# The latents' merge and output projection in plain fp32 instead of high and low parts

**Trace summary.** One profiled execution on the slowest core, in us unless ns is written; L12 is line 12 of the kernel. 1 busy time (PEld: TensorE's weight loads), 2 busy tenths in 40 slices (PEclk: granted clock), 3 DMA queues, 4 the chain that ended last, 5 costly groups with the idle time before them and its releaser, 6 DMA issues. The chain is left out here.

```text
span 5094.5 us, 43662 instructions
## 1 busy us (share of the span) xinstructions
PE 4028.3 (79%) x13059; PEld 2047.3 (40%) x13059; DVE 2945.2 (58%) x6592; ACT 1314.6 (26%) x2679; POOL 2843.7 (56%) x2611
## 2 busy tenths in 40 slices
PE   7889678898788888788777977889877777776776
PEld 4675346653333333244324543565322222222222
DVE  1127997716555565565543699772556555655644
ACT  2433234511122232233111332451211111111111
POOL 0001665305767776777773066540477777777774
PEclk9999789899999999999999988899999999999999
DMA  6663988737999999999996298882599999999997
GB/s 227 199 186 126 327 321 286 241 95 277 381 397 376 400 396 371 366 400 406 407 390 226 84 337 305 304 268 86 200 366 367 370 393 381 375 382 365 369 392 288
DMA packets 699356, 1583.47 MB, mean 311 GB/s; under 512 B 52344, under 2 KB 368752, under 8 KB 698736
## 3 DMA queue, kind: packets, MB, share of 16 engines
q0 software_dynamic: 370656, 1346.63, 69.5%
q1 hardware_dynamic: 323856, 229.86, 14.4%
q10 hardware_dynamic: 4608, 4.20, 0.2%
HBM read 1575.78 MB, written 4.72 MB: 310 GB/s over the span
## 5 line engine op out<-in xcount | busy, mean ns | idle before, releaser
L657 PE MATMUL pair<-vbuf_lat,diag 128*128 128x512 f32 x4096 | 2024.7, 623 | 705.0 <-DMA vbuf_lat<-in_expert_v,idx_lat 679.3
L657 PEld LDWEIGHTS pair<-vbuf_lat,diag 128*128 128x128 f32 x4096 | 716.1, 192 | 1952.2 <-DMA vbuf_lat<-in_expert_v,idx_lat 1092.8
L636 POOL DMA_INDIRECT vbuf_lat<-in_expert_v,idx_lat x1024 | 1160.2, 1133 | 404.0 <-issue 203.8
L1731 DVE CUSTOM_DVE_ANT_0 ubuf_lat<-hT,ubuf_lat 128x1024 f32<-128x1024 f32 x768 | 935.2, 1224 | 722.9 <-DMA ubuf_lat<-in_expert_u,idx_lat 720.5
L629 POOL DMA_INDIRECT ubuf_lat<-in_expert_u,idx_lat x1024 | 1071.4, 1046 | 418.5 <-issue 234.4
L629 POOL DMA_INDIRECT ubuf_ctx<-in_expert_u,idx_ctx x256 | 289.1, 1129 | 564.7 <-DVE araw L1731 289.9
L1120 ACT ACTIVATE diag<-cst,coef 128x128 f32<-128x128 f32 x1024 | 326.8, 389 | 1064.5 <-DVE coef L1737 1060.6
L657 PE MATMUL pair<-hT,slot 128*128 128x512 f32 (+1 forms) x2048 | 580.7, 444 | 15.0 <-DVE hT L1450 14.9
L1731 DVE CUSTOM_DVE_ANT_0 ubuf_lat<-xnat,ubuf_lat 128x1024 f32<-128x1024 f32 x256 | 311.7, 1224 | 257.8 <-DMA ubuf_lat<-in_expert_u,idx_lat 256.8
L657 PEld LDWEIGHTS pair<-hT,slot 128*128 128x128 f32 x2048 | 322.5, 199 | 257.4 <-issue 254.6
L1120 ACT ACT_TABLE_LOAD x313 | 401.6, 1283 | 77.6 <-DVE mT_lat L1617 50.4
(11 more groups left out here) (319 smaller groups left out, 4024.8 us busy)
## 6 DMA issues: line engine op xcount, KB each, us to landing
slot<-in_w_mod SPq DMA_DIRECT2D x48, 1024.0 KB, 7.7
wraw<-in_w_in SPq DMA_DIRECT2D x80, 512.0 KB, 5.2
slot<-in_w_in SPq DMA_DIRECT2D x32, 1024.0 KB, 7.0
slot<-in_w_query SPq DMA_DIRECT2D x32, 1024.0 KB, 5.3
slot<-in_w_in SPq DMA_DIRECT2D x32, 512.0 KB, 4.9
wraw<-in_w_gla_out SPq DMA_DIRECT2D x32, 512.0 KB, 8.6
wraw<-in_w_out SPq DMA_DIRECT2D x32, 512.0 KB, 5.0
ubuf_lat<-in_expert_u,idx_lat POOLq DMA_INDIRECT x1024, 6.5
```

The lines of the kernel that those rows point to most:

```text
L636: pool.indirect_dma_start(peer[s].v[n % ring_v][:, :], None, v_rows, bass.IndirectOffsetOnAxis(ap=index[:, p // PICKS, p % PICKS:p % PICKS ...
L657: return pe.matmul(out, lhsT, rhs, start=first, stop=last)
L1731: v.tensor_tensor_reduce(rows_of, x, rows_of, 1.0, 0.0, ALU.mult, ALU.add, araw[n % 3][:, p % GS:p % GS + 1]).then_inc(s_dot, 1)
```

**Timings so far.**

| what | value |
|---|---|
| time, median of 3 runs | 5125.47 us (5105.1 to 5128.31) |
| the profiled execution's own time | 5096.34 us |
| its span | 5094.5 us |
| TensorE busy | 4028.3 us, 79% |
| VectorE busy | 2945.2 us, 58% |
| GpSimd busy | 2843.7 us, 56% |
| ScalarE busy | 1314.6 us, 26% |
| moved by DMA | 1583.47 MB, mean 311 GB/s |
| mean granted TensorE clock | 0.952 |
| chain that ended last | DMA of `vbuf_lat` 16%, TensorE 15% of the span |

**Task.**

```python
    y_gla = (o * jax.nn.silu(r)) @ w_gla_out
    ...
    y_four = four @ w_four_out
    merged = jax.nn.sigmoid(z_gla) * y_gla + jax.nn.sigmoid(z_four) * y_four
    return merged @ w_out, s_f.astype(h.dtype), s_b.astype(h.dtype)
...
        x = x + g1 * mix
        h = _rmsnorm(x, norm2[l]) * (1 + sc2) + sh2
        x = x + g2 * _peer(h, w_query[l], sub_keys[l], expert_u[l], expert_v[l])
```

**Patch.** For the latents the merge and the output projection take the weights and activations as loaded, as the context's do already: one fp32 product in place of three. ScalarE's copies to high parts and VectorE's subtractions go, with their tiles and semaphores. TensorE waits for the weights' loads and for the merged result directly. The nominal times of the fixed order stay.

```diff
-    hLow = place("hLow", [P, KC, T], F32R, at=[cursor[0]])
...
-        if s == LAT:
-            a.oL = place("oL", [P, KC, n], F32R, at=[zone + o_at])
-            a.fourL = place("fourL", [P, GROUPS, n], F32R, at=[zone])
-            a.mL = place("mL", [P, KC, n], F32R, at=[zone + 16 * n])
-            a.fourH = place("fourH", [P, GROUPS, n], F32R, at=[zone + 48 * n])
-            a.oH = place("oH", [P, KC, n], F32R, at=[zone + 64 * n])
-            a.hmH = place("hmH", [P, KC, n], F32R, at=[zone + 96 * n])
-            a.mH = place("mH", [P, KC, n], F32R, at=[zone + 96 * n])
...
-            def three(dst, high, low, mov_high, mov_low, first, last):
-
-                mm(dst, high, mov_high, first, False)
-                mm(dst, high, mov_low, False, False)
-                return mm(dst, low, mov_high, False, last)
...
-                hl = [hLow[:, k, COLS[s]] for k in range(KC)]
                 for z in range(KC):
                     for i in range(4):
                         yield at(MERGE_US + MERGE_Z_US * z + 5.6 * i)
                         product = 4 * z + i
                         if z == 0 and i == 0:
                             pe.wait_ge(s_f2c, i0 + 1)
-                        if s == LAT:
-                            if z == 0:
-                                pe.wait_ge(*((s_hms, l + 1), (s_hms, l + 1), (s_os, l + 1), (s_fs, l + 1))[i])
-                            pe.wait_ge(s_wl, 4 * (l * KC + z) + i + 1)
-                        else:
-                            pe.wait_ge(*loaded(("z", l, s, z, i)))
+                        pe.wait_ge(*loaded(("z", l, s, z, i)))
                         if product >= nb:
                             pz, pi = divmod(product - nb, 4)
                             pe.wait_ge(s_ze if pi < 2 else s_mg, z_no(l, s, pz) + 1)
                         w = slot_of(("z", l, s, z, i))
                         depth, dst = GROUPS if i == 3 else KC, b.all[product % nb][:, 0:n]
                         for k in range(depth):
-                            if s == LAT:
-                                wh, wl = (high4[w], low4[w]) if i == 3 else (high8[w], low8[w])
-                                high = (a.hmH, a.hmH, a.oH, a.fourH)[i]
-                                low = hl[k] if i < 2 else (a.oL, a.fourL)[i - 2][:, k, :]
-                                last = three(dst, wh[:, k, :], wl[:, k, :], high[:, k, :], low, k == 0, k == depth - 1)
-                            else:
-                                moving = hs[k] if i < 2 else (a.oT, a.fourT)[i - 2][:, k, :]
-                                last = mm(dst, (raw4[w] if i == 3 else raw8[w])[:, k, :], moving, k == 0, k == depth - 1)
+                            moving = hs[k] if i < 2 else (a.oT, a.fourT)[i - 2][:, k, :]
+                            last = mm(dst, (raw4[w] if i == 3 else raw8[w])[:, k, :], moving, k == 0, k == depth - 1)
                         last.then_inc(s_part[i], 1)
 
                 for chunk in range(KC):
                     yield at(OUT_US + OUT_C_US * chunk)
-                    if s == LAT:
-                        pe.wait_ge(s_owl, l * KC + chunk + 1)
-                    else:
-                        pe.wait_ge(*loaded(("out", l, s, chunk)))
+                    pe.wait_ge(*loaded(("out", l, s, chunk)))
                     if chunk >= nb:
                         pe.wait_ge(s_x1[s], l * KC + chunk - nb + 1)
                     w = slot_of(("out", l, s, chunk))
                     for k in range(KC):
                         if chunk == 0 and k == 0:
                             pe.wait_ge(s_ze, z_no(l, s, KC))
-                        if s == CTX:
-                            if chunk == 0 and k in (0, KC - 1):
-                                pe.wait_ge(s_mg, z_no(l, s, KC if k else KC - 1))
-                            last = mm(b.all[(4 * KC + chunk) % nb][:, 0:n], raw8[w][:, k, :], a.mT[:, k, :], k == 0, k == KC - 1)
-                            continue
                         if chunk == 0 and k in (0, KC - 1):
-                            pe.wait_ge(s_ms, 2 * l + (2 if k else 1))
-                        last = three(b.all[(4 * KC + chunk) % nb][:, 0:n], high8[w][:, k, :], low8[w][:, k, :], a.mH[:, k, :], a.mL[:, k, :], k == 0, k == KC - 1)
+                            pe.wait_ge(s_mg, z_no(l, s, KC if k else KC - 1))
+                        last = mm(b.all[(4 * KC + chunk) % nb][:, 0:n], raw8[w][:, k, :], a.mT[:, k, :], k == 0, k == KC - 1)
                     last.then_inc(s_out, 1)
...
-                if s == LAT:
-                    yield at(FOURIER_US + 10.0)
-                    act.wait_ge(s_f1, f0 + 2 * nt)
-                    af(a.hmH[:, :, :], hT[:, :, COLS[s]], ACT.Copy).then_inc(s_hmh, 1)
-
-                def high_part(z, i):
-                    what = ("z", l, s, z, i)
-                    act.wait_ge(*loaded(what))
-                    w = slot_of(what)
-                    high, whole = (high4[w], raw4[w]) if i == 3 else (high8[w], raw8[w])
-                    af(high[:, :, :], whole[:, :, :], ACT.Copy).then_inc(s_wh, 1)
-
-                def high_out(chunk):
-                    if chunk < KC:
-                        what = ("out", l, s, chunk)
-                        act.wait_ge(*loaded(what))
-                        w = slot_of(what)
-                        af(high8[w][:, :, :], raw8[w][:, :, :], ACT.Copy).then_inc(s_owh, 1)
-
-                if s == LAT:
-                    for i in range(4):
-                        yield at(FOURIER_US + 15.0 + i)
-                        high_part(0, i)
                 yield at(FOURIER_US + 20.0)
                 act.wait_ge(s_f2, i0 + 1)
-                if s == LAT:
-                    af(a.oH[:, :, :], a.oT[:, :, :], ACT.Copy).then_inc(s_oh, 1)
                 yield at(FOURIER_US + 26.0)
                 for g in range(GROUPS):
                     last = af(a.fourT[:, g, :], b.all[g][:, 0:n], ACT.Copy)
                 last.then_inc(s_f2c, 1)
-                if s == LAT:
-                    act.drain()
-                    af(a.fourH[:, :, :], a.fourT[:, :, :], ACT.Copy).then_inc(s_fh, 1)
                 for z in range(KC):
...
-                    if s == CTX:
-                        continue
-                    if z == KC - 1:
-                        yield at(x0 + 13.5)
-                        af(a.mH[:, 0:z, :], a.mT[:, 0:z, :], ACT.Copy).then_inc(s_mh, 1)
-                    for i in range(4):
-                        yield at(x0 + 14.0 + 1.5 * i)
-                        if z < KC - 1:
-                            high_part(z + 1, i)
-                        elif i < 2:
-                            high_out(i)
-                if s == LAT:
-                    yield at(OUT_US + 3.0)
-                    act.wait_ge(s_mg, z_no(l, s, KC))
-                    af(a.mH[:, KC - 1, :], a.mT[:, KC - 1, :], ACT.Copy).then_inc(s_mh, 1)
-                    for chunk in (2, 3):
-                        yield at(OUT_US + 4.0)
-                        high_out(chunk)
...
-                    if s == LAT:
-                        high_out(k + 4)
...
-                def low_part(z, i):
-                    dve.wait_ge(s_wh, 4 * (l * KC + z) + i + 1)
-                    w = slot_of(("z", l, s, z, i))
-                    low, whole, high = (low4[w], raw4[w], high4[w]) if i == 3 else (low8[w], raw8[w], high8[w])
-                    tt(low[:, :, :], whole[:, :, :], high[:, :, :].bitcast(F32), ALU.subtract).then_inc(s_wl, 1)
-
-                def low_out(chunk):
-                    if chunk < KC:
-                        dve.wait_ge(s_owh, l * KC + chunk + 1)
-                        w = slot_of(("out", l, s, chunk))
-                        tt(low8[w][:, :, :], raw8[w][:, :, :], high8[w][:, :, :].bitcast(F32), ALU.subtract).then_inc(s_owl, 1)
-
-                if s == LAT:
-                    yield at(FOURIER_US + 14.0)
-                    dve.wait_ge(s_hmh, l + 1)
-                    tt(hLow[:, :, c], hT[:, :, c], a.hmH[:, :, :].bitcast(F32), ALU.subtract).then_inc(s_hms, 1)
-                    for i in range(4):
-                        yield at(FOURIER_US + 16.5 + i)
-                        low_part(0, i)
-                    yield at(FOURIER_US + 24.0)
-                    dve.wait_ge(s_oh, l + 1)
-                    tt(a.oL[:, :, :], a.oT[:, :, :], a.oH[:, :, :].bitcast(F32), ALU.subtract).then_inc(s_os, 1)
-                    yield at(FOURIER_US + 28.5)
-                    dve.wait_ge(s_fh, l + 1)
-                    tt(a.fourL[:, :, :], a.fourT[:, :, :], a.fourH[:, :, :].bitcast(F32), ALU.subtract).then_inc(s_fs, 1)
-
                 nb = len(b.all)
                 for z in range(KC):
                     x0, zn = MERGE_US + MERGE_Z_US * z, z_no(l, s, z)
-                    for i in range(4 if s == LAT else 0):
-                        yield at(x0 + 15.0 + 1.5 * i)
-                        if z < KC - 1:
-                            low_part(z + 1, i)
```

(22 more changed lines are left out.)

**After the run.** Change in run time: -0.29%.

| | before | after |
|---|---|---|
| median of 19 runs each | 5104.33 us (5088.88 to 5128.31) | 5095.11 us (5075.38 to 5114.02) |
| ratio to before, 95% interval | | 0.9971 (0.9958 to 0.9984) |
| TensorE busy in the profiled execution | 4028.3 us | 4090.6 us |
| VectorE busy | 2945.2 us | 2831.7 us |
| ScalarE busy | 1314.6 us | 1216.9 us |

The kernel became a little faster: by the ratio 0.29%, 15 us, with an interval of 8 to 21 us. The two medians of the table lie 9 us apart, inside that interval. The median of before stands 21 us lower over 19 runs than over the first 3 (5125.47 us).

What follows compares the result with a forecast made beforehand. TensorE was to bound the merge: 194 us, plus 55.4 us of projection and some 3 us of stalls, ending near 1050 us as before. Sum 0, give or take 10 us a layer: 5127 us, range 5098 to 5155 us.

Steps and rivals of the forecast that it cites:

- the base of the sum: Whole kernel: the time of the kernel before, taken as 5125 us, to which the predicted change was added.
- the sum of the change: Merge and projection: merge gives back 7 to 10 us, projection takes 8 to 10; 0, give or take 10 us a layer.
- with some 3 us of stalls: First layer, merge to projection's end: some 3 us of stalls move the end from 1047 to 1050 us.
- one plain fp32 product goes to TensorE as two instructions: Fourier stage's 32 products are 64 instructions, 0.866 us each product; a product in three parts takes 0.70 us.
- TensorE becomes the bound of the merge: Merge: no product waits for a split; VectorE's work and 175 us of transfers fit under TensorE's 194 us.
- some 3.5 us of the 5.75 us of wait ahead of the merge's first product should go: Merge's opening, first layer: about 3.5 us of wait goes with ScalarE's high copy; merge starts near 797.6 us.
- the 4 us by which a pass exceeded its 19.6 us of products: Merge before the change: passes of 23.6 us, 4 us over their products, as TensorE waits for VectorE's splits.
- The projection was predicted to take 8 to 10 us more: Output projection: its 64 products take 55.4 us in place of 44.8; the projection takes 8 to 10 us.
- The strongest way to slower: Merge: four weight slots come late, TensorE stalls 4 us a pass, 5190 us; slower by over 0.5% had chance 0.15.

**Why the prediction was right or wrong.**

- The prediction said 5127 us, no change within 0.5%, in a range of 5098 to 5155 us. Measured were 5095.11 us, by the ratio 0.29% less than before (0.16 to 0.42%). No change within 0.5% was right, the time lies 3 us under the range.
- The main cause of the outcome is a gain and a loss that nearly cancel, as the prediction had it. The loss is the form of the product: a plain fp32 product of 512 columns is two instructions of 0.43 us, 0.86 us at the full clock, the three single ones 0.70 us. With plain products, but all splits (ScalarE's high copies and VectorE's subtractions) still made and waited for, the kernel took 5174.06 us, 65 us more than the 5109.29 us of before. The gain is that TensorE no longer waits for splits: from 5174.06 us the time falls by 79 us, to the 5095.11 us of the changed kernel, when they go. With the three single products kept and VectorE's subtractions alone left out, the kernel took 5056.13 us, 53 us less than before; so splits held up the short products too.
- The step that decided the miss is the base of the sum. The prediction added its sum to 5125.47 us, the median of three runs of before that lay between 5105.1 and 5128.31 us; over 19 runs that median is 5104.33 us. That is 21 of the 32 us between 5127 and 5095, and no matter of the change: the same sum on 5104 would have put 5095 well inside a range as wide. Of the other 11 us, 1.5 are what the forecast stood above its own base, and 9 are left for the sum of the change: it was put at 0, give or take 10 us a layer, and came out in the two profiles at -2.8 us in the first layer and -5.1 us in the second.
- The term of the sum that failed is "with some 3 us of stalls", which TensorE was to have between the merge's start and the end of the projection. In the merge there are none: after the merge's first product TensorE doesn't wait until the projection is under way, and the chain of waits of the second layer has it as one piece of 199.40 us. From the first table product to the last projected chunk the prediction's terms come to 29.9 + 194 + 55.4 + 3 = 282.3 us, and the changed kernel took 30.0 + 192.3 + 57.5 = 279.8 us: the merge with its stalls was put 4.7 us too long, the projection, with a wait of 1.2 us that stood there before the change too, 2.1 us too short. Also, the sum was made for the first layer and repeated for the second, where TensorE had waited 23.3 us for low parts before the change and not 22.0; so more was won there.
- The step "one plain fp32 product goes to TensorE as two instructions", read from 64 instructions for 32 table products, was right. The whole forecast hung on it: with 0.43 us a product the change would have looked like a gain of 77 us of TensorE time a layer. In the changed kernel the 256 products of the tables and the merge take 220 us busy, 0.86 us each. The Trainium skill, "FP8 and Floating Point Precision", section "TensorE Precision Notes", says that true fp32 goes through the array in four passes. Four times 512 columns at 2.4 GHz would be 0.853 us, an estimate from that page; the trace agrees with 0.86.
- The step "TensorE becomes the bound of the merge" was right. A pass was predicted at 24.2 us and takes 24.03; TensorE is busy 50.00 of 50 us in a window within the merge, and VectorE waits for it 6 us or more in each pass, where TensorE had waited for VectorE.
- The step that some 3.5 us of the 5.75 us of wait ahead of the merge's first product should go was right: 2.24 us are left. The merge starts 5.9 us earlier on the profile's clock, as the table products had begun 2.4 us earlier too.
- What the prediction read wrongly, with little effect on its sum: it took the 4 us by which a pass exceeded its 19.6 us of products for waiting alone. The waits for low parts were 22.0 us in all, 3.1 us a pass; some 13 us of busy time, from the Fourier products to the first layer's projection, were lost to TensorE's lower clock level behind such waits (0.91 granted on the mean, 1.00 after). The change gives that back as well. Idleness alone, 35 us less against 36 us of longer products, would come out at nothing.
- The projection was predicted to take 8 to 10 us more, though the prediction's own products, 55.4 against 44.8 us, differ by 10.6. It is 9.4 us longer, and its cost is paid by the wait for the merged result's low part that went. With the merge alone made plain, the stretch from the Fourier products to the last projected chunk took 279.6 and 278.2 us in the two layers, with both plain 279.8 and 279.8. With the projection alone made plain the kernel took 5108.29 us, the same as before.
- The strongest way to slower, weight slots that come too late beside the gathers at 4 us a pass, didn't come: TensorE waits for no weight's load in the merge, with the transfers at 0.96 of their time in a window within it.
- What stays open: the stretches that the change touches became 7.9 us shorter in the two profiles, the medians lie 9 us apart, and the gain by the ratio is 15 us (8 to 21). With the merge alone plain they were 9.7 us shorter and the gain 23 us (12 to 34). Whether anything outside them gained is not shown; there the expert stages vary by 2152 to 2166 us and 1588 to 1627 us between profiles of the six kernels, in no order with their edits.

**What to carry to other kernels.**

Before pricing a change between fp32 and split single products, count instructions per product in the trace: here plain fp32 takes two, and a group's mean is that of one instruction. When preparation for a faster product stands on an engine whose order is fixed and which also waits for gathers, its price is the wait of the fast engine and the lower clock behind it, not its busy time; here the slower products, which need no preparation, used up nearly all that this gave back. Judge a change of under 0.5% by the stretch it touches, and take its base from more than three runs.

**What the runs showed of the hardware.**

- Without VectorE's subtractions the transfers reached a share of 1.04 and 376 GB/s in a window where they had stood at 0.94 and 326 GB/s: a share of 0.94 in a stage didn't mean that the stage was bound by them.
- A wait of 4.47 us was followed by 5.3 us of instructions 0.43 us apart instead of 0.23. Behind a wait of 2.24 us TensorE kept its full clock in both layers of the changed kernel and in the second layer of the kernel with the merge alone made plain (12 instructions in 5.21 us, granted clock 1.00); in that kernel's first layer the same wait was followed by 8 instructions in 5.21 us at 0.67. So the length of the wait alone didn't decide it.
